# Who makes x's low parts, and when x's high parts are cast, in the opening units of the gate stage of a hybrid encoder step

## The diff under test

GpSimd makes no remainders of x any more: VectorE makes all eight of every run. ScalarE casts the first two runs before the first sample's exponentials, and the third run behind the first unit's sigmoid; before, it cast the first run ahead of the exponentials and the other two behind them, ahead of the sigmoid. On VectorE the remainders of the third run come behind the first unit's multiplication and no longer ahead of it. The semaphores follow.

```diff
-    BY_POOL = (2, 5)
...
         @block.gpsimd
-            def x_low(n):
-                for k in BY_POOL:
-                    pool.wait_ge(x_hi_done, KT * n + k + 1)
-                    pool.tensor_tensor(run_of(x_lo[k], n), run_of(x_raw[k], n), run_of(x_hi[k], n).bitcast(F32),
-                                       ALU.subtract).then_inc(x_lo_pool, 1)
...
-            pool.memset(prob[:, PAST + DSEQ:FIRST_A], 0.0).then_inc(x_lo_pool, 1)
-            pool.wait_ge(ahead.x_in, 16 * KT)
-            x_low(0)
-            x_low(1)
-            x_low(2)
+            pool.memset(prob[:, PAST + DSEQ:FIRST_A], 0.0).then_inc(padded, 1)
...
         @block.tensor
                         pe.wait_ge(x_hi_done, KT * n + k + 1)
-                        if k in BY_POOL:
-                            pe.wait_ge(x_lo_pool, len(BY_POOL) * n + BY_POOL.index(k) + 2)
-                        else:
-                            pe.wait_ge(x_lo_dve, by_dve_before[KT] * n + by_dve_before[k] + 1)
+                        pe.wait_ge(x_lo_done, KT * n + k + 1)
...
         @block.vector
             def x_low(n):
                 for k in range(KT):
-                    if k not in BY_POOL:
-                        dve.wait_ge(x_hi_done, KT * n + k + 1)
-                        dve.tensor_tensor(run_of(x_lo[k], n), run_of(x_raw[k], n), run_of(x_hi[k], n).bitcast(F32),
-                                          ALU.subtract).then_inc(x_lo_dve, 1)
+                    dve.wait_ge(x_hi_done, KT * n + k + 1)
+                    dve.tensor_tensor(run_of(x_lo[k], n), run_of(x_raw[k], n), run_of(x_hi[k], n).bitcast(F32),
+                                      ALU.subtract).then_inc(x_lo_done, 1)
...
                 factors(i)
+                multiply(NCH * i)
                 if i == 0:
                     x_low(2)
-                multiply(NCH * i)
                 multiply(NCH * i + 1)
...
         @block.scalar
             x_high(0)
+            x_high(1)
             for i in range(DEC):
                 exponent(i)
+                gate(NCH * i)
                 if i == 0:
-                    x_high(1)
                     x_high(2)
-                gate(NCH * i)
-                if i >= 1:
+                else:
                     store(i - 1)
                 high(i + 1)
                 gate(NCH * i + 1)
```

More of the change, by code:

```diff
@@ L1216, in gates_and_sample @@
     NU = NZ * NCH
-    BY_POOL = (2, 5)
-    by_dve_before = [sum(i not in BY_POOL for i in range(k)) for k in range(KT + 1)]
     with ExitStack() as ctx:
@@ L1245, in gates_and_sample @@
         mixed_b, mixed_a, post_b, post_a = (mixed[:, i * P:(i + 1) * P] for i in range(4))
-        x_hi_done, x_lo_dve, x_lo_pool = mk.sem("x_hi_done"), mk.sem("x_lo_dve"), mk.sem("x_lo_pool")
+        x_hi_done, x_lo_done, padded = mk.sem("x_hi_done"), mk.sem("x_lo_done"), mk.sem("padded")
         w_hi_done, w_lo_done = mk.sem("w_hi_done"), mk.sem("w_lo_done")
@@ L1380, in turn @@
                     if i == 0:
-                        pe.wait_ge(x_lo_pool, 1)
+                        pe.wait_ge(padded, 1)
                     wait(pe, out_dve, i)
```

## What the kernel has to compute

```python
h = rms_norm(x, pre_norm_g)
qA, kA, vA, zA, qB, kB, vB, zB = split_in(h, w_in)
oA = window_attn_sample(qA, [cache_a_k, kA], [cache_a_v, vA], sinks)
oB = diff_out(diff_attn_sample(qB, [cache_b_k, kB], [cache_b_v, vB], lam))
mix = concat(oA * silu(zA), oB * silu(zB)) @ w_out
```

## The kernel as it stood

| what | before |
|---|---|
| median of 3 runs | 851.92 us (850.08 to 1125.2) |
| the profiled execution's own time | 851.04 us |
| its span in the trace | 849.2 us |
| PE (TensorE matmul) busy | 794.9 us, 94% |
| DVE (VectorE) busy | 412.8 us, 49% |
| ACT (ScalarE) busy | 334.1 us, 39% |
| POOL (GpSimd) busy | 172.0 us, 20% |
| mean granted TensorE clock | 0.977 |

### One profiled run, no edit

One profiled execution on the slowest core, in us unless ns is written; L12 is line 12 of the kernel. 1 busy time (PEld: TensorE's weight loads), 2 busy tenths in 40 slices (PEclk: granted clock), 3 DMA queues, 4 the chain that ended last, 5 costly groups with the idle time before them and its releaser, 6 DMA issues. The chain is left out here.

```text
span 849.2 us, 13153 instructions
## 1 busy us (share of the span) xinstructions
PE 794.9 (94%) x5207; PEld 710.6 (84%) x5207; DVE 412.8 (49%) x979; ACT 334.1 (39%) x698; POOL 172.0 (20%) x159
## 2 busy tenths in 40 slices
PE   5999999999997989878879999998999998999998
PEld 5999999999984766655559998897999995698997
DVE  6743221210127989679972222232623426975553
ACT  7421011100005878779774344334421213652011
POOL 0121121221201000045534323222121200122220
PEclk9999999999997999979999999999899999999999
DMA  9142333303002000085026767760551100113211
GB/s 355 29 146 102 127 137 133 106 25 106 3 5 71 1 2 1 2 325 189 1 100 234 255 231 240 268 237 27 180 197 50 49 1 14 54 33 105 106 44 69
DMA packets 36425, 92.58 MB, mean 109 GB/s; under 512 B 4744, under 2 KB 14472, under 8 KB 34184
## 3 DMA queue, kind: packets, MB, share of 16 engines
q1 hardware_dynamic: 33488, 81.69, 27.2%
q10 hardware_dynamic: 2880, 10.11, 3.2%
HBM read 76.13 MB, written 16.58 MB: 109 GB/s over the span
## 5 line engine op out<-in xcount | busy, mean ns | idle before, releaser
L233 PE MATMUL in_acc<-in_x_hi,w_hi 128*128 128x384 f32 x216 | 75.1, 348 | 8.5 <-DVE in_x_lo L490 8.5
L234 PE MATMUL in_acc<-in_x_lo,w_hi 128*128 128x384 f32 x216 | 74.3, 344 | 0.0
L235 PE MATMUL in_acc<-in_x_hi,w_lo 128*128 128x384 f32 x216 | 74.2, 344 | 0.0
L233 PE MATMUL in_acc<-in_x_hi,in_w_hi 128*128 128x384 f32 x216 | 72.6, 336 | 0.0
L235 PE MATMUL in_acc<-in_x_hi,in_w_lo 128*128 128x384 f32 x216 | 72.2, 334 | 0.0
L234 PE MATMUL in_acc<-in_x_lo,in_w_hi 128*128 128x384 f32 x216 | 72.2, 334 | 0.0
L233 PE MATMUL mrg_acc<-mrg_a_hi,w_hi 128*128 128x384 f32 x192 | 66.3, 345 | 5.1 <-DVE mrg_a_lo L1888 3.6
L235 PE MATMUL mrg_acc<-mrg_a_hi,w_lo 128*128 128x384 f32 x192 | 65.3, 340 | 0.0
L234 PE MATMUL mrg_acc<-mrg_a_lo,w_hi 128*128 128x384 f32 x192 | 65.3, 340 | 0.0
L918 ACT ACTIVATE ahead_ring<-ahead_ring,diff_nmax 128x1024 f32<-128x1024 f32 (+7 forms) x64 | 49.0, 769 | 40.9 <-DVE diff_nmax L875 40.6
L233 PE MATMUL mrg_acc<-mrg_a_hi,mrg_w_hi 128*128 128x384 f32 x192 | 64.6, 337 | 0.0
(11 more groups left out here) (254 smaller groups left out, 1931.1 us busy)
## 6 DMA issues: line engine op xcount, KB each, us to landing
ahead_ring<-kb_cache SPq DMA_DIRECT2D x16, 1024.0 KB, 7.2
ahead_ring<-vb_cache SPq DMA_DIRECT2D x16, 1024.0 KB, 8.7
qo<-xT SPq DMA_DIRECT2D x15, 576.0 KB, 6.9
w_raw<-w_in SPq DMA_DIRECT2D x10, 512.0 KB, 3.7
plane<-w_in SPq DMA_DIRECT2D x9, 512.0 KB, 4.2
h_scratch<-qo SPq DMA_DIRECT2D x8, 576.0 KB, 3.8
plane<-h_scratch SPq DMA_DIRECT2D x8, 576.0 KB, 15.3
yT<-mrg_mix SPq DMA_DIRECT2D x7, 576.0 KB, 2.8
```

Source lines behind the costliest of these rows:

```text
L233: pe.matmul(out, w_hi, x_hi, start=start, stop=False)
L234: pe.matmul(out, w_hi, x_lo, start=False, stop=False)
L235: return pe.matmul(out, w_lo, x_hi, start=False, stop=stop)
```

## On the chip

The edit saved 1.2% of the run time.

| what | before | after |
|---|---|---|
| median | 852.21 us (4 runs) | 841.62 us (4 runs, 839.37 to 843.07) |
| ratio after / before | | 0.9878, 95% interval 0.9857 to 0.9899 |
| the profiled execution's own time | 851.04 us | 843.07 us |
| its span in the trace | 849.2 us | 841.3 us |
| mean granted TensorE clock | 0.977 | 0.985 |

The kernel became faster, by 10.3 us in this comparison (8.6 to 12.2). One of the four runs of the kernel before took 1125.2 us; the ratio leaves it out, and the other three have a median of 851.92 us.

What follows compares the result with a forecast made beforehand. TensorE was taken to set the pace. The opening's 5.6 us gain, less part of a 2.5 us GpSimd stall, left 3.1 to 5.6, taken as 4: 851.0 - 4 = 847.0 us, range 844.0 to 850.5.

Steps and rivals of the forecast that it cites:

- the two waits: Opening of the stage: TensorE idles 3.12 us before the second unit and 1.99 us before the third.
- the slow unit: Second unit in the opening: at granted clock 0.72 it takes 6.10 us, where about 4.2 would do.
- ScalarE's order of casts: Before the second unit: the 3.12 us wait exists because ScalarE casts the second run only behind its exponentials.
- an earlier sigmoid: Before the third unit: the sigmoid's table load (1.28 us) moves forward, the product with it ends near 439.5.
- The sum: Opening, VectorE's remainders pacing TensorE: the third unit ends near 444.5 instead of 450.1, 5.6 us gained.
- near 434.0: Second run's remainders: VectorE starts them when its bias work ends; TensorE starts the second unit near 434.6.
- at 0.547 us each: VectorE's remainders in the opening: each takes 0.547 us, so the third run's eight last to 443.9.
- I expect part of those 2.5 us as a stall: End of the opening: GpSimd's 2.50 us weight remainder meets VectorE's last remainders, leaving 3.1 to 5.6 us of gain.

## Review

### Why the prediction was wrong

The forecast was 4 us less than the 851.0 us of one profiled run, 847.0 us, with a range of 844.0 to 850.5; the median measured was 841.62 us. The main cause of the gain is that TensorE no longer waits in the opening of the stage: the two waits of 3.12 and 1.99 us are gone, and so is the half-clock stretch behind the first, in which the second unit took 6.10 us instead of 4.27. That is 6.94 of the 7.07 us by which the opening became shorter, from 28.74 to 21.67 us, in both traces of the kernel after.

- **Where the time was to be had was right.** The prediction summed the two waits and the slow unit to 6.9 us, and the runs show all of it gained. It said that ScalarE's order of casts made the first wait, and it let the third unit follow from an earlier sigmoid, its product and the last remainders. With the second run's cast alone put back behind the exponentials, a wait of 2.44 us came back before the second unit and nowhere else; with the third run's cast put back ahead of the sigmoid and its remainders ahead of the first multiplication, 2.67 us came back before the third unit and nowhere else.
- **The first step that failed: the time VectorE needs for its remainders.** The sum let VectorE start the second run's remainders "near 434.0" and make them "at 0.547 us each", so that TensorE would start the second unit near 434.6 and VectorE would reach 443.9 with the third run. The 434.0 was kept from the trace of the kernel before, where six remainders of the first run took 4.53 us beside two by GpSimd; with GpSimd out of it eight took 3.84 us. On the times of that trace (the stage's start at 426.98 us) VectorE started at 433.20 and TensorE at 433.90, 0.7 us sooner than forecast. And the length of one remainder was taken for the pace of a row of them: eight take 3.83 us, 0.47 us from start to start, less than the 0.52 us in which TensorE uses one up (three matmuls of 0.17 us). So VectorE did not hold up the third unit, which the sum had it do, and was through with its last remainder at 441.78 and not at 443.9. The sum's 5.6 us should have been 7.1: 0.7 us from the earlier start, the rest from the pace.
- **The second step that failed: "I expect part of those 2.5 us as a stall"** from GpSimd's remainder of the weight, for which 1.6 us were taken off. There was no stall. GpSimd began at 443.46 us, when VectorE had started its last remainder of x (at 443.2 us, 0.55 us long), and all 24 remainders took 0.550 to 0.559 us. The margin was 0.3 us, and it came from the first step: VectorE was 2.1 us ahead of the forecast. The mechanism is real: with GpSimd still making two of eight remainders and only the order changed, VectorE was later, met the weight's remainder, and one remainder of x took 2.728 us; the opening took 24.26 us. This is what the other half of the change is worth: 0.3 us of the opening alone, but 2.6 us together with the order.
- **The range was too narrow.** Its low end, 844.0 us, is 851.0 us less about all that the waits and the slow unit could give; with the opening's 7.07 us the sum comes to that end of the range, and the median lies another 2.4 us below it. In the eight traces the stage began between 426.0 and 430.3 us, though no kernel changed the code ahead of it, and the merge took 253.5 to 256.4 us: several microseconds move from run to run without the change having a part in them.
- **What stays open.** The first comparison gave 8.6 to 12.2 us, the second, with the same kernel, 3.7 to 8.5. The opening accounts for 7.1 us in both traces of it; in the second comparison and in the five of the other edited kernels the change of the time, by its ratio, lay within 1.1 us of that of the opening. The first pair of traces has another 2.77 us in the merge, where all of it is TensorE's busy time (247.94 us before, 245.12 after, for 1306 matmul records each). It is time at half clock: in the merge's first 10 us the granted clock was 0.70 before and 0.83 after, and in the 20 us from 100 us behind its start 0.91 and 1.00. That last stretch parts all eight traces: it is at 0.91 in the three long merges (255.8 to 256.4 us) and at 1.00 in the five short ones (253.5 to 253.6). But two kernels whose opening was about as long as before or longer (28.45 and 31.47 us) had the short merge, and one whose opening was 4.65 us shorter had the long one. What brings that half-clock stretch about, and whether the earlier end of the stage makes it rarer, the runs don't settle.

On the meeting of the two engines the Trainium skill ("SBUF — State Buffer", section "Who interferes with whom") says that the port pair which VectorE and GpSimd share is an exclusive lock, that a VectorE instruction with two inputs in SBUF contends with a GpSimd instruction that reads SBUF, and that the order of issue decides which of the two is blocked. The traces agree. With only the order changed, a remainder of x, which has two such inputs, began at 445.7 us, just behind GpSimd's 2.47 us instruction at 445.55, took 2.728 us, and ended 0.4 us after it. In the kernel after, the multiplication, whose other input is the accumulator, took 0.56 us at 443.79 us, inside GpSimd's 443.46 to 445.97 us.

### What to carry to other kernels

Where one engine is the bottleneck, look for its first waits after a stage begins: here an order of work that suits the steady state, with the casts of two of three runs behind the softmax's exponentials, cost 5.1 us of waits and 1.8 us of half clock once per execution. Price a row of like instructions by start to start and not by the length of one, and don't keep a time from the trace of before when the change removes what set it. And when an order is changed, ask which pairs of engines then run side by side: moving the small remainders off GpSimd was worth next to nothing alone (an opening of 28.45 against 28.74 us), and 2.6 us once the order had changed.

### What the runs showed of the hardware

- The granted clock behind TensorE's waits differed from wait to wait. Before the second or third unit, waits of 3.12, 2.86, 2.68 and 2.67 us were followed by matmuls 0.32 us apart (the level of 1.2 GHz), and waits of 1.99, 2.46 and 2.44 us were not (0.17 us apart, 2.4 GHz). In the kernel before, TensorE first worked on at full speed, from 436.90 to 438.25 us, and fell then; behind the wait of 2.86 us it was slow from its first matmul on. So a wait that is shortened or moved can move the half-clock stretch rather than end it. With VectorE making all remainders in the old order, half clock left the second unit and came to the third, which took 5.76 us instead of 4.27; with the first wait filled with matmuls of no use, it did the same, and the opening grew to 31.47 us. The Trainium skill ("TensorE: Matmul & The Clock Gate", section "What's actually happening") says that the slow clock is the state of rest and that activity releases it. The run with the filled wait agrees, in that the second unit ran at a granted clock of 1.00 when TensorE had been kept at work, and in the kernel before at 0.72 behind 3.12 us of idle time.
- TensorE's part between the opening and the merge took 137.09 or 137.10 us in all eight traces, at a granted clock of 1.00, while the start of the stage moved by 4.3 us and the length of the merge by 2.9 us.
